# Gathered rows with their second operand in PSUM, other first loads, picks in three pieces and a ring of ten rows

**Profile.** One profiled execution on the slowest core, in us unless ns is written; L12 is line 12 of the kernel. 1 busy time (PEld: TensorE's weight loads), 2 busy tenths in 40 slices (PEclk: granted clock), 3 DMA queues, 4 the chain that ended last, 5 costly groups with the idle time before them and its releaser, 6 DMA issues.

```text
span 4542.2 us, 41705 instructions
## 1 busy us (share of the span) xinstructions
PE 4006.0 (88%) x12950; PEld 2156.9 (47%) x12950; DVE 3055.5 (67%) x6581; ACT 1062.1 (23%) x2380; POOL 1864.3 (41%) x1524
## 2 busy tenths in 40 slices
PE   5999989799999888899767988988889998899993
PEld 1444438566655545565543434444444443444441
DVE  0111137633337976795776888998899888988798
ACT  0111113244411355676541100110101110011110
POOL 0000000100010033123136777677767777777784
PEclk8999999589999999999888999999999999999997
DMA  8111135422254387567569999999999999999996
GB/s 309 57 50 52 43 136 153 129 79 73 83 188 150 103 300 276 179 216 295 194 240 346 372 347 336 357 377 336 342 341 377 367 336 344 347 376 391 374 379 247
DMA packets 558252, 1134.97 MB, mean 250 GB/s; under 512 B 44364, under 2 KB 305996, under 8 KB 552928
## 3 DMA queue, kind: packets, MB, share of 16 engines
q0 software_dynamic: 187312, 680.61, 39.7%
q1 hardware_dynamic: 355768, 408.99, 26.9%
q10 hardware_dynamic: 14976, 43.00, 2.4%
HBM read 1048.12 MB, written 84.33 MB: 249 GB/s over the span
## 4 chain that ended last, share of the span: by engine, by line
PE 23%; DVE 23%; POOL 11%; DMA 10%; issue 9%; ACT 1%; SPq 1%; DVEq 0%; ACTq 0%; POOLq 0%
POOL late L1786 10%; DVE tl_acc L2340 7%; DMA late<-in_peer_u,ids 6%; PE tl_ps L1885 5%; DVE late L2333 5%; PE tl_ps L1955 4%; PE tl_ps L2060 2%; PE tl_ps L2046 2%; PE tl_ps L1903 2%; PE tl_ps L1928 2%; PE tl_ps L2006 2%; DMA late<-in_peer_v,ids 1%; POOL big L1798 1%; DMA big<-in_peer_u 1%; PE tl_ps L1859 1%
## 5 line engine op out<-in xcount | busy, mean ns | idle before, releaser
L1786 POOL DMA_INDIRECT late<-in_peer_u,ids x640 | 851.1, 1330 | 862.4 <-DVE late L2333 646.3
L2060 PE MATMUL tl_ps<-big 128*128 128x512 f32 x2048 | 942.6, 615 | 153.6 <-POOL big L1798 150.5
L1786 POOL DMA_INDIRECT late<-in_peer_v,ids x640 | 761.4, 1190 | 415.9 <-DVE tl_acc L2340 245.7
L2340 DVE SCALAR_TENSOR_TENSOR tl_acc<-late,big,tl_acc 128x1024 f32<-128x1024 f32 x640 | 862.8, 1348 | 96.2 <-DMA late<-in_peer_v,ids 42.7
L2333 DVE SCALAR_TENSOR_TENSOR late<-late,tl_h2g 128x1024 f32<-128x1024 f32 x640 | 812.1, 1304 | 159.7 <-DMA late<-in_peer_u,ids 156.1
L2046 PE MATMUL tl_ps<-big 128*128 128x512 f32 x2048 | 905.1, 595 | 0.0
L2060 PEld LDWEIGHTS tl_ps<-big 128*128 128x128 f32 x2048 | 402.5, 198 | 677.3 <-issue 506.0
L2046 PEld LDWEIGHTS tl_ps<-big 128*128 128x128 f32 x2048 | 381.8, 191 | 432.0 <-issue 432.0
L1885 PE MATMUL tl_ps<-big 128*128 128x384 f32 x1152 | 398.5, 497 | 7.0 <-ACT tl_route_or_g L2121 4.7
L2239 ACT COPY big<-tl_ps 128x512 f32<-128x512 f32 x256 | 138.1, 589 | 1047.1 <-PE tl_ps L2033 1047.0
L387 PE MATMUL pj_ps_z<-big,late 128*128 128x512 f32 (+1 forms) x864 | 351.4, 566 | 9.8 <-DMA big<-in_w_in 9.1
(11 more groups left out here) (316 smaller groups left out, 4039.1 us busy)
## 6 DMA issues: line engine op xcount, KB each, us to landing
big<-in_peer_u SPq DMA_DIRECT2D x128, 512.0 KB, 7.2
big<-in_peer_v SPq DMA_DIRECT2D x128, 512.0 KB, 9.1
big<-in_w_merge SPq DMA_DIRECT2D x72, 512.0 KB, 4.0
s_g<-late ACTq DMA_DIRECT2D x32, 1024.0 KB, 6.2
tl_route_or_g<-s_g SPq DMA_DIRECT2D x32, 1024.0 KB, 22.7
big<-in_w_peer_q SPq DMA_DIRECT2D x48, 512.0 KB, 4.8
big<-in_w_branch SPq DMA_DIRECT2D x72, 256.0 KB, 4.4
late<-in_w_ada SPq DMA_DIRECT2D x8, 2048.0 KB, 7.8
```

The lines of the kernel that those rows point to most:

```text
L1786: nc.gpsimd.indirect_dma_start(ring[:, n % R, :], None, table[0], bass.IndirectOffsetOnAxis(ap=keep.ids[:, at:at + 1], axis=0)).then_inc(r ...
L2060: mm = nc.tensor.matmul(ps_o[v % 2][:, b, :], w[:, slot, i * P:(i + 1) * P], vch[:, slot, b * 512:(b + 1) * 512], start=(c == 0), stop=(c ...
L2340: nc.vector.scalar_tensor_tensor(out=acc[:], in0=ring[:, n % R, :], scalar=wts[:, k:k + 1], in1=acc[:], op0=ALU.mult, op1=ALU.add).then_in ...
```

**Starting point.**

| what | value |
|---|---|
| time, median of 3 runs | 4546.19 us (4544.03 to 4553.81) |
| the profiled execution's own time | 4543.83 us |
| its span | 4542.2 us |
| busy share of the span: PE, DVE, POOL, ACT | 88%, 67%, 41%, 23% |
| DMA rate over the span | 249 GB/s |
| DMA rate, 2400 to 4400 us (716 MB, summed over seven stretches) | 358 GB/s |
| highest rate of a 200 us stretch (4200 to 4400 us) | 380 GB/s |
| mean granted TensorE clock over the span | 0.937 |
| main parts of the last chain, share of the span | POOL gathers 10%, `add_row` 7%, DMA of u rows 6%, `dot` 5% |

**Task.**

```python
def peer(x, w_q, keys, u_tab, v_tab):                 # x: 1152 x 1024, tables: 16384 x 1024
    q = (xt @ w_q).reshape(T, 8, 2, 128)
    s = jnp.einsum('thpd,hpkd->thpk', q, keys)        # 128 scores for each half of a head
    v1, i1 = lax.top_k(s[:, :, 0], 16)
    v2, i2 = lax.top_k(s[:, :, 1], 16)
    cand = (v1[..., :, None] + v2[..., None, :]).reshape(T, 8, 256)
    vs, ic = lax.top_k(cand, 16)
    ids = e1 * 128 + e2                               # e1, e2: i1, i2 taken at ic // 16, ic % 16
    gw = softmax(vs)                                  # 128 experts and weights for a token
    act = gelu(einsum('tkd,td->tk', u_tab[ids], x))   # a dot with each gathered row of u
    return einsum('tk,tkd->td', gw * act, v_tab[ids]) # a weighted sum of gathered rows of v
# then x = x + g2 * peer(h2), y = rms_norm(x, g_final)
```

**Patch.** Four things are changed, all in `tail` and its `Picker`.

1. From the second gathered tile on, `dot` reads the tile's tokens from PSUM (a copy is made once a tile, by DVE) and `add_row` reads and writes its sum in PSUM. To make room, the turned u and the dots of a step have one PSUM bank each in place of two; the two halves of a turn stand on either side of the dots.
2. The first loads of the last stage stand in another order: the first half of the routing matrix is loaded in the units, v's first chunks come before the waits on stores, and the others are spread over the first steps.
3. A pick of the last stage is cut into three pieces, 8 rows apart.
4. Once the rows of the units are done, the ring has ten slots; the two new ones lie in SBUF that the units used. `dacc` gets its first values by a copy, with no memset.

```diff
@@ ring and PSUM
+    RD = R + 2
+    NX = (N0 + R) // R * R
+    slot_of = [n % R if n < NX else (n - NX) % RD for n in range(NROW)]
-        ring = late[:, 0:R * D].rearrange("p (r n) -> p r n", r=R)
+        ring = [late[:, r * D:(r + 1) * D] for r in range(R)] + [gate[:]...[:, 0:D], hot_or_fin[:, D:2 * D]]
-        ps_o = [ps[:, 2 * b:2 * b + 2, :] for b in range(2)]
-        ps_t = [ps[:, 4 + b, :] for b in range(2)]
-        ps_a = [ps[:, 6 + b, :] for b in range(2)]
+        ps_row = ps[:, 0:2, :].rearrange("p b n -> p (b n)")
+        ps_o = [ps[:, b:b + 2, :] for b in (2, 6)]
+        ps_t, ps_a = ps[:, 4, :], ps[:, 5, :]
@@ SyncE
+                if kind == "query" and g == NG - 1 and j == 8:
+                    ...
+                    load_g(0, 0)
+            load_u(2)
+            load_v(0)
+            load_v(1)
             for k in range(2):
                 sp.wait_ge(st_sc[k], 16 * TILES * PH // 2)
...
-            load_u(2)
-            load_g(0, 0)
             load_g(0, 1)
-            load_v(0)
-            load_v(1)
             load_u(3)
...
-            for s in range(GC, 2 * GC):
-                load_v(s)
...
             for s in range(NCH):
+                if 1 <= s <= GC:
+                    load_v(GC + s - 1)
@@ GpSimd, gather(n)
-                if n >= R:
-                    pool.wait_ge(used, n - R + 1)
+                if last_in[n] >= 0:
+                    pool.wait_ge(used, last_in[n] + 1)
@@ TensorE
             for s in range(NCH):
                 if s + 1 < NCH:
-                    turn_u(s + 1)
+                    turn_u(s + 1, 0)
                 dots_of(s)
+                if s + 1 < NCH:
+                    turn_u(s + 1, 1)
                 if s >= GC:
                     values(s - GC)
@@ VectorE
+                if k == 0 and gi >= 1:
+                    s_.link(nc.vector.tensor_copy(ps_row, h2g[:]))
-                nc.vector.scalar_tensor_tensor(out=ring[:, n % R, :], in0=ring[:, n % R, :], scalar=1.0, in1=h2g[:], ...
+                nc.vector.scalar_tensor_tensor(out=ring[slot_of[n]], in0=ring[slot_of[n]], scalar=1.0, in1=ps_row if gi else h2g[:], ...
...
+                into = ps_row if n >= ROWS else acc[:]
-                nc.vector.scalar_tensor_tensor(out=acc[:], in0=ring[:, n % R, :], scalar=wts[:, k:k + 1],
-                                               in1=acc[:], op0=ALU.mult, op1=ALU.add).then_inc(used, 1)
+                nc.vector.scalar_tensor_tensor(out=into, in0=ring[slot_of[n]], scalar=wts[:, k:k + 1],
+                                               in1=into, op0=ALU.mult, op1=ALU.add).then_inc(used, 1)
...
                 if n in pick_rows:
-                    pick_gather(number_of(gj, h), gj, h)
+                    first_pick(number_of(gj, h))
+                if n - PICK_GAP in pick_rows:
+                    picker.best_of(...)
+                if n - 2 * PICK_GAP in pick_rows:
+                    picker.places_of(...)
```

More of the change, by code:

```diff
@@ L1325, in top16, with counted @@
         link(last)
-    def pick(self, dve, step, number, halves, shifted, ids, picked, picked_value, keep_e12=None):
-        nc = self.nc
-        count = [0]
+    def counted(self, dve, step, number, done):
+        count = [number * PICK + done]
         def link(ins):
@@ L1338, in link, with halves_of @@
             count[0] += 1
-            dve.wait_ge(step, number * PICK + count[0])
+            dve.wait_ge(step, count[0])
+        return link
+    def halves_of(self, dve, step, number, halves):
+        nc, link = self.nc, self.counted(dve, step, number, 0)
         nc.vector.memset(self.hold[:, 0:1], 0.0)
@@ L1346, in pick, with best_of @@
                                      self.v16[:, 1, :].unsqueeze(1).to_broadcast(square), ALU.add))
+    def best_of(self, dve, step, number, shifted):
+        nc, link = self.nc, self.counted(dve, step, number, TOP16 + 1)
         nc.vector.memset(self.hold[:, 0:1], 0.0)
@@ L1349, in pick, with places_of @@
         nc.vector.tensor_tensor(shifted, self.vs[:], self.vs[:, 0:1].to_broadcast([P, TOPK]), ALU.subtract)
+    def places_of(self, dve, step, number, ids, picked, keep_e12=None):
+        nc, link = self.nc, self.counted(dve, step, number, 2 * TOP16 + 1)
         nc.vector.tensor_scalar(self.part[:, 0, :], self.ic[:], 4, None, ALU.logical_shift_right)
@@ L1464, in tail @@
     N0 = dots_before[NU]
+    RD = R + 2
+    NX = (N0 + R) // R * R
+    slot_of = [n % R if n < NX else (n - NX) % RD for n in range(NROW)]
+    filled = [slot_of[:n + 1].count(slot_of[n]) for n in range(NROW)]
+    last_in = [max([m for m in range(max(0, n - RD), n) if slot_of[m] == slot_of[n]], default=-1) for n in range(NROW)]
     weights_slot = 129
@@ L1490, in step_of @@
         return GC + sum(r <= n for r in step_rows)
+    PICK_GAP = 8
     pick_rows = {ROWS * (gi - 1) + 8 + 26 * j: (gi, j) for gi in range(2, len(GATHER)) for j in range(PH)}
@@ L1531, in tail @@
         gfin = hot_or_fin[:, 0:D]
-        ring = late[:, 0:R * D].rearrange("p (r n) -> p r n", r=R)
+        ring = [late[:, r * D:(r + 1) * D] for r in range(R)] + [gate[:].rearrange("p b n -> p (b n)")[:, 0:D], hot_or_fin[:, D:2 * D]]
         heads = sb("tl_heads", [P, 4, 2, P])
@@ L1569, in tail @@
             sem(f"tl_{n}") for n in ("picked", "pick_step", "used", "dots_done", "gelu_done", "ex_in", "ex_done"))
-        row_in = [sem(f"tl_row_in{k}") for k in range(R)]
+        row_in = [sem(f"tl_row_in{k}") for k in range(RD)]
         h2g_in, x1_in, x1d_in, h2t_in, end_in, gate2_in = (
@@ L1631, in load_head, with load_u, load_v, load_g @@
                 sp.dma_start(heads[:, number % 4].rearrange("p a n -> p (a n)"), T["sc"][t, h]).then_inc(head_in[number % 4], 16)
+            def load_u(s):
+                sp.wait_ge(t_done, 2 * (s - 2) + 2)
+                sp.dma_start(ut_in[:, s % 2, :], T["peer_u"][0, s * P:(s + 1) * P, :]).then_inc(u_in[s % 2], 16)
+            def load_v(s):
+                g = s // GC
+                if g >= 2:
+                    sp.wait_ge(pv_done, GC * (g - 1))
+                sp.dma_start(vch[:, s % (2 * GC), :], T["peer_v"][0, s * P:(s + 1) * P, :]).then_inc(v_in[s % (2 * GC)], 16)
+            def load_g(o, b):
+                if o >= 2:
+                    sp.wait_ge(w_done, OCT * (o - 1))
+                part = slice(16 * b, 16 * b + 16)
+                sp.dma_start(gp[:, o % 2, part].rearrange("p b c t -> p b (c t)"),
+                             T["g"][part, :, OCT * o * BLK:OCT * (o + 1) * BLK].rearrange("b p n -> p b n")).then_inc(gp_in[o % 2], 16)
             sp.dma_start(bm[:], T["b_merge"][0].rearrange("(c p) -> p c", p=P), allow_slow_non_contiguous=True).then_inc(bm_in, 16)
@@ L1686, in _ @@
                         sp.dma_start(ut_in[:, s, :], T["peer_u"][0, s * P:(s + 1) * P, :]).then_inc(u_in[s], 16)
[L1688 to L1703, removed]
+                if kind == "query" and g == NG - 1 and j == 8:
+                    sp.wait_ge(h_out, 2 * TILES)
+                    for b in range(GT):
+                        sp.wait_ge(st_x1[b], 16 * NG)
+                    for b in range(2):
+                        sp.wait_ge(st_h2[b], 16 * ((TILES + 1 - b) // 2))
+                    for b in range(2):
+                        sp.wait_ge(g_stored[b], 16 * (BLK // 2))
+                    load_g(0, 0)
+            load_u(2)
+            load_v(0)
+            load_v(1)
             for k in range(2):
                 sp.wait_ge(st_sc[k], 16 * TILES * PH // 2)
[L1707 to L1710, removed]
             for b in range(2):
@@ L1731, in _ @@
                     load_u(s + 2)
+                if 1 <= s <= GC:
+                    load_v(GC + s - 1)
+                if s == 3:
+                    sp.dma_start(gate2, T["mod"][0:1, 5 * D:6 * D].to_broadcast([P, D])).then_inc(end_in, 16)
+                    sp.dma_start(gfin, T["g_final"].rearrange("(a d) -> a d", a=1).to_broadcast([P, D])).then_inc(end_in, 16)
+                    sp.dma_start(x1g, T["x1"][GATHER[0]]).then_inc(x1_in, 16)
                 if s >= 2 * GC:
@@ L1781, in gather @@
                     pool.wait_ge(fy_t, NLATE)
-                if n >= R:
-                    pool.wait_ge(used, n - R + 1)
+                if last_in[n] >= 0:
+                    pool.wait_ge(used, last_in[n] + 1)
+                elif n >= R:
+                    pool.wait_ge(sum_done, 2 * DC * NG)
+                    pool.wait_ge(gm_done, NBATCH)
                 table, k = (T["peer_u"], k) if k < PICKS else (T["peer_v"], k - PICKS)
                 at = half_of(gi) + k
-                nc.gpsimd.indirect_dma_start(ring[:, n % R, :], None, table[0], bass.IndirectOffsetOnAxis(
-                    ap=keep.ids[:, at:at + 1], axis=0)).then_inc(row_in[n % R], 16)
+                nc.gpsimd.indirect_dma_start(ring[slot_of[n]], None, table[0], bass.IndirectOffsetOnAxis(
+                    ap=keep.ids[:, at:at + 1], axis=0)).then_inc(row_in[slot_of[n]], 16)
```

(85 more changed lines are left out.)

14 lines of the change are left out of this document (5 added, 9 removed).

**Forecast.** It took the transfers as the bound: 716 MB at 372 to 376 GB/s in place of 358 saves 75 to 96 us, reordered loads 10, single banks cost some; together 90 us less, 4456 us, range 4405 to 4505.

**After the run.** The kernel now needs 3.2% less time.

The changed kernel takes 4398.84 us (median of 4 runs, 4397.82 to 4409.33) against 4545.55 us before on the same chip: a ratio of 0.9679, with a 95% interval of 0.966 to 0.9698. That is 147 us less. The profiled execution took 4409.33 us, the highest of the four, with a span of 4407.7 us.

The account below looks back on a forecast made before the run.

Parts of the forecast that it names:

- the loop: Last stage: DVE frees a slot, POOL issues a gather, the row lands; TensorE waits for it, 146.2 us.
- the cap of the sum: Last stage: transfers are near their limit; 716 MB at 372 to 376 GB/s instead of 358 takes 75 to 96 us less.
- A row 130 ns shorter by its operand in PSUM: DVE's `dot` and `add_row`: about 1,000 rows at some 130 ns less each, 130 us of DVE.
- The gathers should shorten too: POOL's gathers, 1345 ns each, should shorten if DVE's reads hold them up; no size given.
- Picks in pieces and ten slots raise the rate of stretches with picks: Last stage: rows stay under way while DVE picks, so the 348 GB/s there should rise to the other stretches' 372.
- Reordered loads, 10 us: First loads of the last stage: they use a stretch with a DMA share of 0.70, estimated at 10 us.
- Single banks cost some us: Single PSUM banks cost some us in the first steps, where no `values` covers the copies.
- The way to the other side: `add_row` gets no shorter; single banks cost 0.6 us in each of 128 steps, 77 us: about 4560 us; slower had chance 0.05.
- TensorE doesn't forbid the gain: TensorE leaves room for the gain: its waits are 146.2 us in the 2600 to 4400 us window alone.

**Why the prediction was wrong.**

It forecast 90 us less (4456 us, between 4405 and 4505), and 147 us less were measured, 4398.84 us. The direction and the loop were right, the size was not.

**The main cause of the outcome.** Rows came too late, because DVE's rows with two operands in SBUF and POOL's work held each other up. Before the change a gather held POOL 1345 ns (u) and 1189 ns (v) in the mean, and 1.99 us in a run of dots; with the second operand in PSUM it holds it 943 to 945 ns. DVE's rows were held in turn: 81 of them took some 1 us longer each, all beside POOL's elementwise `weigh`. With late rows `weigh` came late, and TensorE waited for it 150.5 us before and 16.6 us after: 134 us, most of the gain. With the operand put back in SBUF alone, the kernel took 4471.08 us, 72 us more than the whole change; with the operand in PSUM but whole picks and a ring of eight, it took 4428.33 us, 104 us less than with neither (4532.57 us). Picks in pieces and the ring of ten are the second part: 61 us alone, some 17 to 30 us beside the operand.

**The step that failed: the cap of the sum.** It held that the transfers were near their limit and would go from 358 GB/s to 372 to 376, and so took 75 to 96 us off. Measured from 2600 to 4300 us are 387 GB/s in place of 356, and 396 GB/s in one stretch of 300 us. The same sum at 387 GB/s, 716 MB in 1850 us, gives 150 us less, as was measured; since 387 is the rate of the changed kernel itself, this shows that the cap was the wrong term and not what sets the rate. The error was to take the rate of a stretch in which the loop still held the transfers back as near the highest there is. The 372 GB/s come from such a stretch, with a DMA share of 0.98; the 376 was measured nowhere. The kernel before had 380 GB/s over its best 200 us, a slice of 391 GB/s in its profile, and 401 GB/s at a share of 1.03 in 2500 to 2550 us. The share is not a gauge that stops at 1. Nor do 396 GB/s show the transfers' own limit: TensorE was busy 298.26 of those 300 us, so it had hardly any time left in which to go faster.

The Trainium skill ("HBM Reference", section "Specifications (TRN2)") gives about 358 GB/s as a core's part of the memory's rate, and says that a core that streams alone measures well above it, about 425 GB/s. The 387 and 396 GB/s here, with one core at work, agree with the second statement.

**A row 130 ns shorter by its operand in PSUM.** The size was near (109 and 76 ns), the reason was not. The operand in PSUM makes the operation itself no shorter: its undisturbed length was there before, as the kernel before shows in shortest, median and longest for `dot`, `add_row` and `add_dense`:

```profile
L2333 DVE SCALAR_TENSOR_TENSOR late<-late,tl_h2g x492: 1210/1221/3381, 2600.1 to 4291.7; 128x1024 f32<-128x1024 f32 x164
...
L2340 DVE SCALAR_TENSOR_TENSOR tl_acc<-late,big,tl_acc x385: 1277/1284/2752, 2819.8 to 4298.8; 128x1024 f32<-128x1024 f32 x193
L2417 DVE TENSOR_TENSOR late<-late,tl_ps x103: 1208/1215/1221, 2602.5 to 4280.7; 128x1024 f32<-128x1024 f32 x103
```

The medians, 1221 and 1284 ns, are those of after, 1216 and 1287; only rare long ones, up to 3381 ns, made the means 1325 and 1363. These were the 81 rows that ran beside `weigh`, 81 us longer in all than at the median. And DVE's time was only about half of what the operand brought: with some 85 us given back to DVE by an idle reduction behind each row, gathers still short, the kernel took 4430.98 us, 32 us more, where the operand back in SBUF cost 72.

**The gathers should shorten too.** Right, and more than the prediction made of it: it had no number in the sum, though the timeline showed POOL at half of DVE's pace in a run of dots.

**Picks in pieces and ten slots raise the rate of stretches with picks.** Right: from 348 to 392 GB/s together with the operand in the stretch from 2700 us. With the operand alone it was already 383, with picks and ring alone 369.

**Reordered loads, 10 us.** Possible, but not shown. Two kernels that differ in them alone took 4436.18 and 4428.33 us, with intervals that overlap. Banks, copy and loads together were worth some 19 us (10 to 27), and what part of that is the loads stays open. The stretch ahead of the stage, which the loads were to use, has the DMA share of 0.70 that it had.

**Single banks cost some us.** Not seen: banks, split turn and loads together took 4532.57 us, ratio 0.9959 to the kernel before. The way to the other side, 0.6 us in each step and 4560 us in the end (a time that the prediction doesn't add up from its 77 us), did not come about either: TensorE's steps follow every 14.61 us where nothing holds them.

**TensorE doesn't forbid the gain.** Right: its wait of 146.2 us, named as room, was nearly all given back. But it is close now. 123 steps of 14.61 us, four times 6.87 us of `values` and 6 us to its last matmul make 1831 us (worked out from the trace); `values` took 2033.1 us before and takes 1893.4 us.

**What to carry to other kernels.**

Where POOL sends indirect transfers beside DVE, look in the timeline at how far apart the sends are while DVE runs operations with two SBUF inputs; if they keep DVE's pace, and not their own length, move one operand to PSUM. Where both engines work on SBUF at the same time, compare the mean length of an operation with its median and its longest: a gap between them, as 1325 against 1221 and 3381 ns here, points to a few that were held, and the timeline shows by what. Before the transfers are taken as the cap, take the highest rate of any short slice and not the mean of a long stretch that still waits. Two cures of one shortage are not to be added up: here 104 and 61 us alone made 134 us together.

**What the hardware showed unexpectedly.**

A gather's 0.94 us became 1.99 us, one for each two dots, which start 1.15 us apart, when DVE had both operands in SBUF; beside `add_row`, which start 1.39 us apart, it became 1.08 us. A row of 1.22 or 1.28 us with both operands in SBUF took up to 3381 ns when it met POOL's `weigh`, and ended 1.09 us behind it; no row with its second operand in PSUM took over 1292 ns. The DMA share rises above 1 (1.03 at 396 GB/s). A one-element memset on DVE, 59 ns long by its record, moved the next dot by some 9 ns; a reduction of 96 values, 247 ns long by its record, moved it by about 165 ns.
